# Reordering the opening and four block seams of a hybrid flow backbone on one core

## What was changed

- In the opening VectorE makes only the latents' reciprocal ahead of the modulation vectors; the context's stands between the latents' block and the context's.
- ScalarE executes a one-column Sqrt directly behind the conditioning's Silu, so that the root's table is loaded there.
- The matmuls of `run_on` are gone.
- The context in the opening's first quad runs with all four weights at once, at lags 0, 0, 2, 2.
- At the four seams, `late` ends one step sooner: at d = 14 the quad's first low part is made ahead of the normed chunk.

```diff
@@ first_quad @@
-                    if key == (0, 1) and st == 0:
+                    if key == (0, 1):
                         pe.wait_ge(lo_made, units[u0].product + 1)
-                        pair_pass(range(u0, u0 + 4), st, last, bank[0:4], (0, 2, 4, 6), key)
+                        pair_pass(range(u0, u0 + 4), st, last, bank[0:4], (0, 0, 2, 2) if last else (0, 2, 4, 6), key)
                         continue
@@ TensorE, opening @@
-            def run_on(times):
-
-                for _ in range(times):
-                    pe.matmul(bank[5][:, 0:2 * P], const("ident"), cst[:, 0:2 * P], start=True, stop=True)
-
...
                     turn_modulation(MOD_FIRST // 4 - 1)
-                    run_on(8)
@@ ScalarE, opening @@
                 cond_ready.done(act.activation(cact[:, :, st], bank[0][:, COND_AT + st * DC:COND_AT + (st + 1) * DC], ACT.Silu), "c")
+            act.activation(early_root[:, 7:8], eps_col[:, 0:1], ACT.Sqrt)
@@ VectorE, add_block @@
-                    late = halved and DC < d < sweep_steps(l, name) - 1
+                    late = halved and DC < d < sweep_steps(l, name) - 2
@@ VectorE, opening @@
-                    for st in range(2):
-                        norm_invert((0, 1), st)
+                    norm_invert((0, 1), 0)
                     modulation_vectors(0, "in")
                     for st in range(2):
+                        if st == 1:
+                            norm_invert((0, 1), 1)
                         for k in range(DC + 1):
```

## The program it belongs to

```python
def rms_norm(x, g):
    xf = x.astype(jnp.float32)
    y = xf * lax.rsqrt(jnp.mean(xf * xf, axis=-1, keepdims=True) + EPS)
    return (y * g.astype(jnp.float32)).astype(x.dtype)

mod = (c_act @ lp['w_mod'] + lp['b_mod']).reshape(c_act.shape[0], 1, 9, D_MODEL)
ada = lambda t, g, shift, scale: rms_norm(t, g) * (1 + scale) + shift
x = x + 0.5 * m(2) * ffn(ada(x, lp['norm_ffn1'], m(0), m(1)), 'ffn1')
y, yc = token_mix(ada(x, ...m(3), m(4)), ada(xc, ...mc(3), mc(4)), ...)
x = x + m(5) * y
x = x + 0.5 * m(8) * ffn(ada(x, lp['norm_ffn2'], m(6), m(7)), 'ffn2')
```

## Baseline

| | us |
|---|---|
| median of 3 runs | 2187.9 (2187.58 to 2188.36) |
| profiled execution | 2188.3 |
| its span | 2186.5 |
| TensorE busy | 2146.8 (98%) |
| VectorE busy | 1447.5 (66%) |
| ScalarE busy | 1022.0 (47%) |
| GpSimd busy | 616.9 (28%) |

### Its profile

One profiled execution on the slowest core, in us unless ns is written; L12 is line 12 of the kernel. 1 busy time (PEld: TensorE's weight loads), 2 busy tenths in 40 slices (PEclk: granted clock), 3 DMA queues, 4 the chain that ended last, 5 costly groups with the idle time before them and its releaser, 6 DMA issues.

```text
span 2186.5 us, 32383 instructions
## 1 busy us (share of the span) xinstructions
PE 2146.8 (98%) x12181; PEld 1793.6 (82%) x12181; DVE 1447.5 (66%) x2042; ACT 1022.0 (47%) x1621; POOL 616.9 (28%) x615
## 2 busy tenths in 40 slices
PE   7999999999999999999999999999999999999998
PEld 4888878987766778987888898888889887889997
DVE  4887887775577456876676784445448858776555
ACT  4544445554455543553344453222235556645444
POOL 0566566402000036344444420000003201261000
PEclk9999999999999999999999999999999999999999
DMA  9476675633343354745545464444546445576564
GB/s 305 149 221 189 171 216 162 177 94 90 97 116 88 90 171 130 207 143 162 155 147 175 128 197 145 145 142 148 153 125 165 116 121 153 152 206 175 184 187 135
DMA packets 471966, 340.64 MB, mean 156 GB/s; under 512 B 13226, under 2 KB 437654, under 8 KB 471686
## 3 DMA queue, kind: packets, MB, share of 16 engines
q1 hardware_dynamic: 441312, 238.06, 37.6%
q0 software_dynamic: 29056, 96.35, 15.1%
q10 hardware_dynamic: 1446, 4.19, 0.5%
HBM read 326.96 MB, written 12.36 MB: 155 GB/s over the span
## 4 chain that ended last, share of the span: by engine, by line
PE 90%; DVE 5%; ACT 2%; issue 2%; DMA 1%; POOL 0%; SPq 0%; DVEq 0%; ACTq 0%; POOLq 0%
PE bank L832 20%; PE bank L833 20%; PE bank L837 19%; PE bank L900 4%; PE bank L910 4%; PE bank L901 3%; PE bank L984 2%; PE bank L990 2%; PE bank L985 2%; DVE w_lo L801 1%; PE bank L1358 1%; PE bank L1334 1%; PE bank L1125 1%; PE bank L1132 1%; PE bank L1126 1%
## 5 line engine op out<-in xcount | busy, mean ns | idle before, releaser
L801 DVE TENSOR_TENSOR w_lo<-raw,w_hi 128x1024 fp32r<-128x1024 f32 (+1 forms) x442 | 583.5, 1322 | 527.3 <-PE bank L837 312.6
L791 ACT ACTIVATE w_hi<-raw 128x1024 fp32r<-128x1024 f32 (+1 forms) x442 | 461.7, 1045 | 621.3 <-PE bank L833 289.2
L832 PE MATMUL bank<-h_hi,w_hi 128*128 128x512 f32 (+1 forms) x1728 | 601.5, 360 | 2.7 <-DVE X L2047 1.5
L833 PE MATMUL bank<-h_lo,w_hi 128*128 128x512 f32 (+1 forms) x1728 | 592.5, 355 | 0.0
L832 PEld LDWEIGHTS bank<-h_hi,w_hi 128*128 128x128 f32 x1728 | 326.5, 189 | 58.9 <-issue 11.8
L837 PE MATMUL bank<-h_hi,w_lo 128*128 128x512 f32 (+1 forms) x1728 | 367.1, 355 | 0.0
L833 PEld LDWEIGHTS bank<-h_lo,w_hi 128*128 128x128 f32 x1728 | 326.7, 189 | 45.4 <-issue 1.0
L837 PEld LDWEIGHTS bank<-h_hi,w_lo 128*128 128x128 f32 x1728 | 291.5, 189 | 45.5
L832 PE MATMUL bank<-inner_hi,w_hi 128*128 128x256 f32 (+1 forms) x654 | 206.2, 337 | 0.0
L833 PE MATMUL bank<-inner_lo,w_hi 128*128 128x256 f32 (+1 forms) x654 | 203.3, 332 | 0.0
L2470 POOL DMA_DIRECT2D wm<-in_w_mod_dram x128 | 92.6, 724 | 362.0 <-DVE gstage L2031 159.3
(11 more groups left out here) (305 smaller groups left out, 3483.3 us busy)
## 6 DMA issues: line engine op xcount, KB each, us to landing
wm<-in_w_mod_dram POOLq DMA_DIRECT2D x128, 512.0 KB, 4.0
raw<-in_w_in_dram SPq DMA_DIRECT2D x108, 512.0 KB, 3.9
raw<-in_ffn_w_down_dram SPq DMA_DIRECT2D x94, 512.0 KB, 3.9
raw<-in_ffn_w_gate_dram SPq DMA_DIRECT2D x88, 512.0 KB, 4.1
raw<-in_ffn_w_up_dram SPq DMA_DIRECT2D x88, 512.0 KB, 4.0
raw<-in_w_out_dram SPq DMA_DIRECT2D x24, 512.0 KB, 4.1
raw<-in_ffn_w_down_dram SPq DMA_DIRECT2D x24, 384.0 KB, 3.9
raw<-in_w_branch_dram SPq DMA_DIRECT2D x16, 512.0 KB, 4.6
```

Of the source, the lines that this page charges most:

```text
L791: act.activation(w_hi[w_slot[n]][:, 0:unit.rows, :], raw[unit.slot][:, 0:unit.rows, :], ACT.Copy).then_inc(hi_made, 1)
L801: dve.tensor_tensor(w_lo[w_slot[n]][:, 0:unit.rows, :], raw[unit.slot][:, 0:unit.rows, :], w_hi[w_slot[n]][:, 0:unit.rows, :].bitcast(F32) ...
L832: pe.matmul(psum, w_hi[s][:, k, :], hi, start=(k == 0), stop=False)
L833: mm = pe.matmul(psum, w_hi[s][:, k, :], lo, start=False, stop=False)
```

## Expected

TensorE, 90% of the span, was taken to bound the kernel. Vectors -0.9, stand +4.3, clock +1.7 and seams -2.0 make +3.1 us on 2188.3, so 2191.4; 0.4 above the median, hence 2191.0, range 2188.0 to 2194.0.

## Measured

About level: a run takes 0.18% more time than it did.

| | before | after |
|---|---|---|
| median | 2188.6 (2187.4 to 2190.1, 22 runs) | 2192.5 (2191.3 to 2195.3, 22 runs) |
| ratio of the medians | | 1.0018, 95% interval 1.0011 to 1.0024 |
| profiled execution, its span | 2188.3, 2186.5 | 2192.9, 2191.1 |
| mean granted clock of TensorE | 0.998 | 0.995 |

The change costs 3.9 us in the medians and 4.6 in the profiled spans. The forecast was +3.1, that is 2191.0 in a range from 2188.0 to 2194.0. It is right in sign and in its main mechanism. Measured are 2192.5, which is 1.5 more: 0.8 of it is the change, and 0.7 the base, since the kernel before has its median at 2187.9 in three runs and at 2188.6 in 22.

The account below looks back on a forecast made before the run.

Parts of the forecast that it names:

- main mechanism: Opening: weight 0's high part is returned later, delaying weight 4's split and the chain to weight 6, where TensorE stands 4.3 us.
- Start of the vectors: Opening: with one reciprocal in front, VectorE starts the modulation vectors 0.9 us earlier, waiting for the last turned modulation row.
- Table load: Opening, ScalarE: moving the root's 1.28 us table load forward is worth nothing; delayed small loads also count nothing.
- The order of the context: Opening's context: weight 0 returned 36 matmuls (4.3 us) later, less 0.9 won, so 3.4 later; TensorE stands 4.3 us.
- the cold start of the opening: Opening without unread matmuls: the clock falls earlier, taken as 0, or 1.0 us if low past chunk 6.
- The clock behind the stand: After TensorE's 4.3 us stand before weight 6: half a low-clock spell, 1.7 us, bounds 0 and 2.1.
- The rival in which the clock stays up: No low clock follows TensorE's new stand before weight 6: 2189.3 us, chance 0.12.
- The seams: Four seams: the quad's first low part made earlier removes TensorE's waits, 0.4 to 0.55 us each, 2.0 in all.
- The counter-wait: Each seam: VectorE 0.83 us later, so TensorE waits 0.2 us for the context's last chunk.
- The slower rival: Seams: VectorE some 1.2 us late, gains nearly nil; 2193.0 us, or 2194.0 with a longer cold start; chance 0.20.
- The sum: Whole kernel: -0.9 + 4.3 + 1.7 - 2.0 = +3.1 us against the kernel before.

Follow-up runs that it names:

- experiment 10: Kernel before with only the context's reciprocal moved behind the latents' block: 2187.8 us, ratio 0.9997.
- experiment 11: Kernel before with only the early one-column Sqrt added, so that the root's table loads early: 2188.4 us, ratio 0.9998.
- experiment 4: Kernel before with the opening's context run with all four weights at lags 0, 2, 4, 6: 2190.9 us, ratio 1.001.
- experiment 3: Kernel before with only the context's order changed, to four weights at lags 0, 0, 2, 2: 2195.5 us, ratio 1.0029.
- experiment 5: Kernel after with eight unread matmuls put behind weight 5, where TensorE stands: 2190.3 us, ratio 1.0008.
- experiment 6: Kernel after with the eight unread matmuls put back in the opening: 2192.1 us, ratio 1.0015.
- experiment 9: Kernel after with VectorE's and GpSimd's additions of the first modulation group cut to 8 columns instead of 512: 2185.8 us, ratio 0.9986.
- experiment 7: Kernel before with only the unread matmuls taken out: 2188.4 us, ratio 1.0.
- experiment 2: Kernel after with the old pair-by-pair order of the context in the opening's first quad: 2186.1 us, ratio 0.9989.
- experiment 1: Kernel before with only the change at the four seams: 2186.4 us, ratio 0.999.
- experiment 8: Kernel after with the context's old order and the eight unread matmuls back in the opening: 2185.9 us, ratio 0.9988.

## Looking back

### Why the prediction was nearly right, and where it was short

**Start of the vectors (-0.9).** Held: -0.88 in the kernel after and in experiment 10, counted from the sums of squares, both with the turned row as the releaser. What failed is the half sentence behind it, "and with them the first normed chunk, the first low weight part and the first product": the first product came only 41.20 - 40.71 = 0.49 earlier.

**Table load (0).** Wrong by 0.33. The root gains 0.51 and not the whole 1.28, as it then waits for the sums; that it is covered by the turned row held. But the edit delays the first `h_hi` by 0.33 (experiment 11), a cost that the prediction put at nothing and looked for elsewhere, in the small loads.

**The order of the context (+4.3, net +3.4).** The mechanism held link by link, and its price per matmul too: 12 matmuls gave 1.43 (experiment 4), 36 gave 4.98 with 0.63 of low clock and 0.08 of later vectors among it (experiment 3). The lateness that remained was +4.37, not +3.4. Of the 0.97 between them 0.33 is the early Sqrt of the paragraph above, 0.08 is the vectors (-0.82 against -0.9), and 0.57 is the term of which the prediction says "I take 0 for it", the cold start of the opening, with 1.0 as the other end. In the kernel after, the low clock lasted to 49.2. Chunk 6's low part was ready at 48.51 + 0.48 = 48.99 (VectorE, L1956), and TensorE came to it only at 49.71; from 43.2 to 68.5 the trace lists no wait of TensorE. It was itself the late one.

What decides is the end of the low spell against chunk 6. It ended at 49.2 in the kernel after (0.57 lost) and at 49.9 in experiment 3 (0.63 lost, with the unread matmuls present), and at 47.7, 46.7 and 46.7 in experiments 5, 6 and 9, at 47.8 in experiment 7 and at 47.2 in experiment 2 (nothing lost, with and without them). So this 0.57 belongs to one execution, and the forecast's 0 held in the four others that were profiled without the unread matmuls and had a low spell (2, 5, 7 and 9); the 0.33 is there in each with the early Sqrt. No run shows that the removal of the unread matmuls costs anything: the medians of the three pairs with and without them differ by 0.4, 0.2 and 0.0 us. What sets the beginning and the length of the spell in an execution stays open.

**The clock behind the stand (+1.7, bounds 0 and 2.1).** Right that it falls, wrong in size: 2.84 in the profiled execution, outside the bounds. The term took the length of the spells seen before, 3.4 us; this one lasted 6.8. Half of the 5.9 us that TensorE worked in it is 2.9. Experiment 5 prices the clock over many executions: 2.2 us. The rival in which the clock stays up, 2189.3 or +1.4 against before, did not come; experiment 5, made to be that case, gives 2190.3 or +1.7. The 1.0 between the times is 0.7 of base and 0.3 of change: TensorE resumes at 83.73, the forecast had 83.3.

**The seams (-2.0, bounds -2.4 and -0.4).** -2.25 in the ledger and -2.2 in experiment 1. VectorE's lateness was forecast at 0.83 and is 0.79, 0.74, 0.81 and 0.76. The counter-wait exists, but at one seam of four, not at each. From the reciprocal to the last low part the first seam took 444.98 - 435.01 = 9.97 us before, and the forecast used that; the three others took 9.62 to 9.68. Of the four seams in the kernel after, three take 9.61 to 9.72 and only the fourth 9.99, and that is the one with the wait. In experiment 1 it is the first. The slower rival wanted VectorE 1.2 us late at each seam and fell.

**The sum.** 3.1, and 0.97 for the resumption (0.33 early Sqrt, 0.57 low clock in the opening, 0.08 vectors), 1.14 for the clock behind the stand and -0.25 for the seams make 4.96, which is the ledger without its last two rows. The medians are at 3.9. That the forecast is only 0.8 from them is in part luck: three terms were short by 0.33, 0.57 and 1.14 in the profiled execution, and over many executions the clock costs less than in that one (2.2 against 2.84).

### To carry to other kernels

When stationary weights are interleaved so that a pass no longer waits for its inputs, count on which matmul each buffer is given back: the next weights are split into it, and where the kernel has been tuned until no slack is left, every microsecond of a later release arrives whole at the end of the chain (1.43 of 1.44 us in experiment 4). Look for an existing small wait whose releaser hangs on that chain, here 0.6 us at L832; it is the place where the lateness comes out. Price a stand in front of TensorE-bound work as the stand plus half of the time that TensorE works in the slow spell behind it, and don't bound the spell by the one seen so far: here it was 3.4 or 6.8 us behind the same stand. When two executions are compared, count from the last event that the edits leave alone, here the sums of squares, whose start wandered from 31.65 to 32.31 us among the kernels without the early Sqrt alone; without that, experiment 11 reads as if its edit did nothing.

### What the runs showed of the hardware

- The spells at the lower clock were 3.4 us long behind the stand in experiments 4 and 6 (stands of 2.0 and 4.1 us) and 6.8 in experiment 3 and the kernel after (4.1 both). In the opening they were 3.4 (before, experiments 4, 6, 10 and 11), 6.8 (3 and 9) and 10.2 (after, 2, 5 and 7), and there was none in experiments 1 and 8. Up to the latents' last chunk before, 1, 3 and 4 are the same program, and they had 3.4, none, 6.8 and 3.4. The prediction knew only the 3.4.
- The same wait of 2.8 us near 1990 is followed by a low clock in some executions (before, experiments 1, 2, 4 to 6 and 9) and by none in others (after, 3, 7, 8, 10 and 11; 3 and 10 have a spell some 30 us earlier). In the kernel before it moves the end by 0.9 us. A single profile therefore can't tell differences of 1 us in the span here.
- A low clock cost nothing while TensorE waited for each chunk: ten microseconds of it in experiment 7 cost nothing that the chain shows (61.55 against 61.58).
- The Trainium skill, ScalarE: Activation LUTs, section "What ACT_TABLE_LOAD costs", adds a drain of about 1.38 us to a load of about 1.28. The load agrees (1.28 us at 67.02), the drain isn't to be seen in this case: the load starts 0.02 behind the split of weight 4 (65.94 + 1.06), and the Silu starts at 68.32, 0.02 behind the load's end.
